# Broadcasting the mLSTM gate rows by matmul instead of by DMA through HBM

### What does this kernel compute?

```python
def step(carry, inp):
    C, n, m = carry
    qc, kc, vc, lic, lfc = inp
    b = jnp.cumsum(lfc, axis=-1)
    a = b + m[..., None]
    dmat = jnp.where(tri, b[..., :, None] - b[..., None, :] + lic[..., None, :], NEG_INF)
    m_t = jnp.maximum(a, jnp.max(dmat, axis=-1))
    sc = jnp.einsum('bhtd,bhsd->bhts', qc, kc) * jnp.exp(dmat - m_t[..., None])
    inter = jnp.exp(a - m_t)
    num = (jnp.einsum('bhts,bhsv->bhtv', sc, vc)
           + inter[..., None] * jnp.einsum('bhtd,bhdv->bhtv', qc, C))
...
```

### What was edited?

The two rows no longer go through HBM. For each head TensorE multiplies a selector (ones in row h, zeros in the other three) with the four rows of `rows`, two matmuls of 512 columns for each of the two rows, into the PSUM buffers of the transposes, as two more turns in their order ("MB" and "IB"). For head 0 this stands between the transposes of the gates and those of k; for the others after groups 34 and 35 of the 48 groups in the head before. VectorE then reads the row from PSUM in the same mask addition and the same scaling of q. SyncE's waits, stores and loads for the rows are gone, and the waits on the scaled q are now on the "IB" buffer being free.

```diff
--- before.py
+++ after.py
@@ -1508,18 +1508,14 @@
         axj = {}
         for h in range(HEADS):
             if h == 0:
-                for key in (("VT0", 0), ("COLS", 0), ("KT", 0), ("VT1", 0)):
+                for key in (("VT0", 0), ("COLS", 0), ("MB", 0), ("IB", 0), ("KT", 0), ("VT1", 0)):
                     axj[key] = len(axj)
             for key in (("HT0", h), ("HT1", h)):
                 axj[key] = len(axj)
             if h < HEADS - 1:
-                for key in (("KT", h + 1), ("VT0", h + 1), ("VT1", h + 1)):
+                for key in (("MB", h + 1), ("IB", h + 1), ("KT", h + 1), ("VT0", h + 1), ("VT1", h + 1)):
                     axj[key] = len(axj)
         s_cst1 = sem("s_cst1")
-        s_rows_out = sem("s_rows_out")
-        s_decay_row = sem("s_decay_row")
-        s_scale_row = sem("s_scale_row")
-        q_scaled = sem("q_scaled")
         m_scaled = sem("m_scaled")
         g_act = sem("g_act")
         g_dve = sem("g_dve")
@@ -1599,6 +1595,15 @@
                 ins = pe.matmul(o[:, i:i + TB], cb(CB_SELH + h, HEADS), gdc[:, :], start=True, stop=True)
             ins.then_inc(ax_pe, 1)
 
+        def pe_rows(pe, h, which):
+            key = (("MB", "IB")[which], h)
+            o = ax_take(pe, key)
+            r = 32 * which
+            for t in range(2):
+                ins = pe.matmul(o[:, t * HALF:(t + 1) * HALF], cst[r:r + HEADS, (CB_SELH + h) * P:(CB_SELH + h + 1) * P],
+                                rows[r:r + HEADS, t * HALF:(t + 1) * HALF], start=True, stop=True)
+            ins.then_inc(ax_pe, 1)
+
         def pe_KT(pe, h):
             pe.wait_ge(m_silu, 2 * h + 2)
             pe_turn(pe, ("KT", h), lambda i: km[:, i * P:(i + 1) * P])
@@ -1616,7 +1621,7 @@
         def pe_ST(pe, h, c):
             a = TB * h + c
             if c == 0:
-                for key in ("KT", "VT0", "VT1"):
+                for key in ("IB", "KT", "VT0", "VT1"):
                     ax_evacuated(pe, (key, h))
             if a:
                 pe.wait_ge(sct_done, a)
@@ -1627,7 +1632,7 @@
             if c == 0:
                 ax_evacuated(pe, ("VT1", h))
                 ax_evacuated(pe, ("VT0", h))
-                pe.wait_ge(q_scaled, h + 1)
+                ax_evacuated(pe, ("IB", h))
                 if h == 0:
                     pe.wait_ge(v_ones, 1)
             if a >= 2:
@@ -1655,7 +1660,7 @@
             return kind, (h if t < 2 else h + 1), k
 
         EARLY_CAT = 6
-        HT_AT, KT_AT, VT_AT = 29, 38, 42
+        HT_AT, MB_AT, IB_AT, KT_AT, VT_AT = 29, 34, 35, 38, 42
 
         def pe_layer1(pe):
             pe.wait_ge(s_cst1, 16)
@@ -1671,6 +1676,8 @@
                     if kind == "v1" and k == 3:
                         pe_VT1(pe, 0, 0)
             pe_cols(pe)
+            pe_rows(pe, 0, 0)
+            pe_rows(pe, 0, 1)
             pe_KT(pe, 0)
             pe_VT1(pe, 0, 1)
             for h in range(HEADS):
@@ -1689,6 +1696,8 @@
                     pe_mix1_group(pe, *side1(h, G))
                     if G == HT_AT:
                         pe_HT(pe, h)
+                    if G in (MB_AT, IB_AT):
+                        pe_rows(pe, h + 1, (MB_AT, IB_AT).index(G))
                     if G == KT_AT:
                         pe_KT(pe, h + 1)
                     if G == VT_AT:
@@ -1711,7 +1720,7 @@
             if h:
                 act.wait_ge(st_done, TB * h)
                 if m == 0:
-                    act.wait_ge(q_scaled, h)
+                    ax_evacuated(act, ("IB", h - 1))
                 else:
                     ax_evacuated(act, ("KT", h - 1))
             base = PC_MCONV + 5 * (HEADS * m + h)
@@ -1912,14 +1921,20 @@
             dve.memset(mden[:, 0:1], 0.0).then_inc(g_ready, 1)
 
         def dve_MB(dve, h):
+            src = ax_full(dve, ("MB", h))
+            if h:
+                dve.wait_ge(sct_done, TB * h)
             mask = cb(CB_MASK_ST).rearrange("p (a t) -> p a t", a=1).to_broadcast([P, TB, P])
-            dve.wait_ge(s_decay_row, 16 * (h + 1))
-            dve.tensor_tensor(dm[:, :, :], dm[:, :, :], mask, ALU.add).then_inc(d_in, 1)
+            ax_done(dve.tensor_tensor(dm[:, :, :], three(src), mask, ALU.add), ("MB", h))
+            ax_evacuated(dve, ("MB", h))
+            dve.memset(mden[:, 0:1], 0.0).then_inc(d_in, 1)
 
         def dve_IB(dve, h):
+            src = ax_full(dve, ("IB", h))
             dve.wait_ge(m_silu, 2 * h + 2)
-            dve.wait_ge(s_scale_row, 16 * (h + 1))
-            dve.scalar_tensor_tensor(qs[:, :], qm[:, :], MSCALE, qs[:, :], ALU.mult, ALU.mult).then_inc(q_scaled, 1)
+            if h:
+                dve.wait_ge(num_done, TB * h)
+            ax_done(dve.scalar_tensor_tensor(qs[:, :], qm[:, :], MSCALE, src, ALU.mult, ALU.mult), ("IB", h))
 
         def dve_sct(dve, h, c):
             a = TB * h + c
@@ -2023,29 +2038,9 @@
             dve_out(dve, 1, XA)
             dve_ffn(dve, 1)
 
-        def sp_rows(sp, h):
-
-            sp.wait_ge(s_rows_out, 32)
-            if h:
-                sp.wait_ge(sct_done, TB * h)
-                sp.wait_ge(num_done, TB * h)
-            else:
-                sp.wait_ge(ax_pe, axj["COLS", 0] + 1)
-            sp.dma_start(dm[:, :, :].rearrange("p c t -> p (c t)"), scratch[KC, h:h + 1, :].to_broadcast([P, S])).then_inc(s_decay_row, 16)
-            sp.dma_start(qs[:, :], scratch[KC, 32 + h:33 + h, :].to_broadcast([P, S])).then_inc(s_scale_row, 16)
-
         def sp_layer1(sp):
             sp.dma_start(cst[:, :], consts[1, :, P:(1 + N_CB) * P]).then_inc(s_cst1, 16)
             for n in range(T_MIX1, T_OUT1 + 4):
-                if n == tile1("o0", 0) + 4:
-                    sp.wait_ge(g_ready, 1)
-                    sp.wait_ge(g_act, 4)
-                    sp.dma_start(scratch[KC, 0:HEADS, :], rows[0:HEADS, :]).then_inc(s_rows_out, 16)
-                    sp.dma_start(scratch[KC, 32:32 + HEADS, :], rows[32:32 + HEADS, :]).then_inc(s_rows_out, 16)
-                    sp_rows(sp, 0)
-                for h in range(1, HEADS):
-                    if n == tile1("q", h) + 4:
-                        sp_rows(sp, h)
                 sp_load(sp, n, n)
 
             sp.wait_ge(ax_pe, len(axj))
...
```

More of the change, by code:

```diff
@@ L2243 @@
     args = [nc.dram_tensor(k, a.shape, mybir.dt.from_np(a.dtype), kind="ExternalInput").ap() for k, a in arrays.items()]
-    scratch = nc.dram_tensor("scratch", (KC + 1, P, S), F32).ap()
+    scratch = nc.dram_tensor("scratch", (KC, P, S), F32).ap()
     out = nc.dram_tensor("y_t", (KC, P, S), F32, kind="ExternalOutput").ap()
```

### What does the profiler show before the change?

How to read it: one execution, slowest core, us unless ns; L and a number is a source line. 1 busy time by engine, 2 the same in 40 slices (tenths; PEclk the granted TensorE clock), 3 DMA queues, 4 the chain that set the end, 5 groups by cost and what they waited for, 6 DMA issues and landing times.

```text
span 2401.8 us, 27066 instructions
## 1 busy us (share of the span) xinstructions
PE 2323.1 (97%) x10536; PEld 1891.1 (79%) x10536; DVE 1251.2 (52%) x1200; ACT 570.7 (24%) x853; POOL 904.4 (38%) x401
## 2 busy tenths in 40 slices
PE   7799999999999999999889999989999999999999
PEld 5577767888888888888767788778888888888887
DVE  5566685265555555544752441453455555445555
ACT  4355433121111111111323333331211111111110
POOL 2112134544344444434542222337344444343433
PEclk9899999999999999999988999999999999999999
DMA  4111103111111111111211111121111111111111
GB/s 168 29 45 44 32 27 111 47 45 49 48 52 44 52 44 51 45 52 49 105 44 36 62 53 37 52 105 53 44 44 53 44 51 46 52 44 52 44 53 79
DMA packets 36901, 131.32 MB, mean 55 GB/s; under 512 B 4568, under 2 KB 4952, under 8 KB 36832
## 3 DMA queue, kind: packets, MB, share of 16 engines
q1 hardware_dynamic: 34384, 121.72, 15.8%
q10 hardware_dynamic: 2448, 8.65, 0.9%
HBM read 117.73 MB, written 8.42 MB: 53 GB/s over the span
## 4 chain that ended last, share of the span: by engine, by line
PE 91%; DVE 4%; ACT 2%; POOL 1%; issue 1%; DMA 0%; SPq 0%; ACTq 0%; DVEq 0%; POOLq 0%
PE pj L1242 40%; PE dn L1262 19%; PE pj L324 17%; PE pj L303 6%; PE dn L630 1%; PE pj L654 1%; POOL ssum L388 1%; PE dn L1609 1%; PE pj L640 1%; PE dn L1637 1%; PE pj L462 1%; PE dn L1646 1%; PE dn L1640 1%; PE dn L1623 0%; PE dn L351 0%
## 5 line engine op out<-in xcount | busy, mean ns | idle before, releaser
L1437 POOL TENSOR_TENSOR w_hi<-w_raw,ones 128x1024 fp32r<-128x1024 f32 x188 | 361.0, 1920 | 1453.8 <-PE pj L1242 574.4
L1439 POOL TENSOR_TENSOR w_lo<-w_raw,w_hi 128x1024 fp32r<-128x1024 f32 x188 | 476.0, 2532 | 14.8
L1307 DVE SCALAR_TENSOR_TENSOR ffn_y<-ffn_h,params,ffn_y 128x1024 f32<-128x1024 f32 x176 | 314.6, 1788 | 120.7 <-ACT ffn_y L1315 111.5
L1315 ACT ACTIVATE ffn_y<-ffn_h,params 128x1024 f32<-128x1024 f32 x88 | 109.6, 1245 | 885.3 <-DVE ffn_h L1296 885.3
L1296 DVE TENSOR_TENSOR ffn_h<-pj,rms_bc 128x1024 f32<-128x1024 f32 x88 | 107.7, 1224 | 372.1 <-PE pj L1242 346.5
L1356 DVE TENSOR_TENSOR res<-dn,res 128x1024 f32<-128x1024 f32 x176 | 215.2, 1223 | 152.2 <-PE dn L1262 152.2
L1242 PE MATMUL pj<-xa_hi,w_hi 128*128 128x512 f32 x704 | 217.8, 391 | 0.0
L1242 PE MATMUL pj<-xa_lo,w_hi 128*128 128x512 f32 x704 | 217.4, 390 | 0.0
L1242 PE MATMUL pj<-xa_hi,w_lo 128*128 128x512 f32 x704 | 217.2, 390 | 0.0
L1242 PE MATMUL pj<-xb_hi,w_hi 128*128 128x512 f32 x704 | 217.1, 389 | 0.0
L1242 PE MATMUL pj<-xb_lo,w_hi 128*128 128x512 f32 x704 | 216.8, 389 | 0.0
(11 more groups left out here) (253 smaller groups left out, 3280.2 us busy)
## 6 DMA issues: line engine op xcount, KB each, us to landing
w_raw<-weights SPq DMA_DIRECT2D x189, 512.0 KB, 3.5
x_first<-x_t SPq DMA_DIRECT2D x8, 512.0 KB, 8.5
res<-x_t SPq DMA_DIRECT2D x8, 512.0 KB, 7.3
scratch<-res ACTq DMA_DIRECT2D x8, 512.0 KB, 2.6
res<-scratch SPq DMA_DIRECT2D x8, 512.0 KB, 6.5
y_t<-res ACTq DMA_DIRECT2D x8, 512.0 KB, 2.6
q_turned<-q_raw SPq DMA_DIRECT2D x16, 128.0 KB, 2.3
k_turned<-k_raw SPq DMA_DIRECT2D x16, 128.0 KB, 2.3
```

What stands on the lines that cost most here:

```text
L1307: dve.scalar_tensor_tensor(y[:, :], h[:, SH - lag:SH - lag + S], f.tap(j, m, q), y[:, :], ALU.mult, ALU.add).then_inc(taps[f.l], 1)
L1315: act.activation(f.y[m][:, :], f.h[m][:, SH:SH + S], ACT.Identity, bias=f.tap(j, m, 3), scale=f.tap(j, m, 2)).then_inc(center[f.l], 1)
L1437: pool.tensor_tensor(whi[:, w, :], raw[:, r, :], ones[:, 0:1].to_broadcast([P, D]), ALU.mult).then_inc(w_high, 1)
L1439: pool.tensor_tensor(wlo[:, w, :], raw[:, r, :], whi[:, w, :].bitcast(F32), ALU.subtract).then_inc(w_ready, 1)
```

### How long did it take before?

| | before |
|---|---|
| time, median of 3 | 2404.32 us (2403.97 to 2404.45) |
| the profiled execution: time, span | 2403.97 us, 2401.8 us |
| PE busy | 2323.1 us (97%) |
| DVE busy | 1251.2 us (52%) |
| ACT busy | 570.7 us (24%) |
| POOL busy | 904.4 us (38%) |
| chain that ended last: PE, DVE, ACT | 91%, 4%, 2% |
| 16 DMA engines, queue of the loads | 15.8% |

### Faster or slower?

New time over old: 1.0067, so slower.

| | before | after |
|---|---|---|
| median of four executions | 2404.29 us | 2418.93 us |
| all executions taken | 2403.97 to 2404.45 us | 2416.93 to 2427.37 us |
| ratio after / before (95% interval) | | 1.0067 (1.0053 to 1.0082) |
| span of the profiled execution | 2401.8 us | 2420.4 us |

The ratio rests on twenty executions of the changed kernel, whose mean is 2420.5 us: 16 us or 0.7% slower, and scattered over 10 us where four of before lay within half a microsecond.

The account below looks back on a forecast made before the run. The prediction took TensorE to set the end, busy 97% of the span. Six broadcasts in heads 1 to 3 (10.8 us) plus head 0 (1.5 us) gave 12.3 us, 0.5% slower: 2416.6 us, between 2412.5 and 2420.0.

Parts of the forecast that it names:

- Nothing comes back in heads 1 to 3: Heads 1 to 3: row DMA was hidden between projections, so removing it saves nothing and six broadcasts lie on the path in full.
- 1.8 us for one broadcast, 10.8 us for six: Heads 1 to 3: each broadcast costs TensorE about 1.8 us, from four record starts 0.47 us apart; six add 10.8 us.
- The clock: Heads 1 to 3: the sum has no term for a clock change; only head 0 was given a slow clock.
- Head 0 loses 1.5 us, as the transposes of k and v stand behind both broadcasts: Head 0: v's transposes end some 7 us later, scores about 3 us; a lifted clock might gain 1 us; taken as +1.5 us.
- The way to a time that isn't slower: Head 0's 4.20 us wait and slow clock go, later broadcasts fall into k and v waits: near 2403 us; faster 0.02.

### Why was the prediction wrong?

The prediction had the direction and the chief cause: TensorE sets the end, the DMA was hidden in heads 1 to 3, and work moved to TensorE there is paid in full. It gave 2416.6 us with an upper bound of 2420.0, and the executions' mean was 2420.5 us, 16 us over the kernel before instead of 12.3. The step that failed is that TensorE keeps its higher clock through heads 1 to 3: a fall of the clock there had no term in the sum, and it cost 6.4 and 4.8 us in the two traces of the changed kernel. The main cause of the measured outcome is the six broadcasts of heads 1 to 3: two of them made the stretch from one head's results to the next head's scores (the hand-over) 4.2 us longer (32.1 to 36.3 us) wherever the clock stayed up, 12.5 us over the three. With the rows of these heads loaded by DMA as before, and only head 0 by matmul, the hand-overs took 32.1 us again and the kernel 2406.36 us. The steps, one by one:

- *Nothing comes back in heads 1 to 3.* Right. Before, TensorE's matmuls had no wait for the rows there (the 0.30 us named as their stop ahead of k's transposes was idle time of the weight loads alone), and in the changed kernel VectorE, ScalarE and GpSimd did the same work in these stretches with TensorE longer by the broadcasts.
- *1.8 us for one broadcast, 10.8 us for six.* Too small: 2.1 us each, 12.5 us for six. The estimate took four times the 0.47 us between the starts of the records of a one-row broadcast, 1.9 us, and rounded it down. It left out the products on either side, which are 0.1 us slower each; the next projection starts 1.91 us after the broadcast's start, behind the one-row broadcast of the kernel before (1219.56 to 1221.47 us below) as behind the new ones. With the contraction widened to all 128 partitions, one broadcast cost 1.7 us, so part of the price belongs to the four-row form.
- *The clock.* This step was missing, and it is the larger error. The prediction took the higher clock for granted in heads 1 to 3. In two traces of the changed kernel, TensorE's granted clock fell from 2.4 to 1.2 GHz behind a broadcast in three of six hand-overs, for 3.4 us in one and some 10 us in the two others, losing 1.6 to 4.8 us each time: 6.4 us in one execution and 4.8 us in the other. No wait of TensorE stands between the start of these hand-overs and the fall: in the worst it was busy 39.78 of 41.10 us, and the missing 1.32 us, its wait for v, come behind the fall. The Trainium skill, "TensorE: Matmul & The Clock Gate", Part 1 (The HAM clock gate), says that activity of TensorE releases its throttle and that idleness brings it back; here the clock fell while the records show TensorE at work, so the measurement decides. The kernel before had shown the same once, right behind the one-row broadcast that the prediction took its price from (timeline of TensorE):

```profile
1219.56 1.98 PE L351 MATMUL dn<-sq_tmp,ones 1*128 1x512 f32 x4
1221.47 0.73 PE L324 MATMUL pj<-xb_hi,w_hi 128*128 128x512 f32 x2
...
1223.44 1.05 PE L324 MATMUL pj<-xb_hi,w_hi 128*128 128x512 f32 x2
```

The next projection's products take 1.05 us there, with no wait in between. All the kernels measured here hold this one-row broadcast unchanged, and the same fall stands right behind it in six of eight traces. What bears out the few rows as the cause: with lone four-row broadcasts, at the changed kernel's places or further apart, five of nine hand-overs show a fall; with the same matmuls over 128 partitions none of six do; with the rows loaded by DMA none of six; with the two four-row broadcasts back to back none of three. These are few stretches of a chance event, and three of the six with 128 partitions have their broadcasts back to back, so the link is likely and not proven; that the pair back to back keeps the clock up may be chance. Why few rows should matter to the clock stays open. The times of the changed kernel's executions go with the clock too: at a mean granted clock of 0.979 they took 2425.0 to 2427.4 us, at 0.984 2417.6 to 2418.0 us. Some scatter has another source: VectorE's work on the gates ahead of head 0 left TensorE waiting 9.8 us instead of 4.2 us in two of the eight traces, the second of the changed kernel among them. That work stands ahead of every broadcast in the program; neither of the two traces of kernels with DMA in heads 1 to 3 shows the longer wait, and what brings it about is open.
- *Head 0 loses 1.5 us, as the transposes of k and v stand behind both broadcasts.* Wrong in sign, though the prediction allowed for a gain of 1 us if the clock came back sooner. It took the broadcasts one after the other, at 3.2 us each; both together took 3.94 us at the lower clock, since one contracts over partitions 0 to 3 and the other over 32 to 35, and such matmuls ran side by side. Issued back to back in heads 1 to 3 too, two took 1.92 us, the time of one, and the kernel 2411.55 us; with all 128 partitions in both, and back to back, they took 1.71 us each again and the kernel 2416.55 us. So, counted from v's first transposes, the later ones ended 4.8 us later than before and not 7, and the scores started 1.1 us later and not 3. The clock was back sooner, and head 0 was 0.94 us shorter.
- *The way to a time that isn't slower: head 0's wait of 4.20 us goes, with it the slow clock after it, and the later broadcasts fall into waits that TensorE has anyway.* Its first half came true and is the gain in head 0. The second half did not happen: the waits for v stayed at 1.32 us in each hand-over, behind the broadcasts.

In the execution that lost 6.4 us to the clock, 12.5 us of broadcasts and this 6.4 us, less 0.94 us in head 0, make 18 of the 18.6 us by which its span is longer than before. The errors in the price of a broadcast (1.7 us too little) and in head 0 (2.4 us too much) nearly cancel: without the clock the sum would be 11.6 us, close to the forecast partly by luck. The twenty executions lost 16 us on the mean, which leaves 4.6 us for the clock and for whatever else differs, such as the gates; how it divides isn't known, as only two of the changed kernel's executions have a trace.

With head 0 alone by matmul the kernel was not faster than before: ratio 1.0011 (1.0001 to 1.0020). Its trace has the heads 0.9 us earlier and the loss behind the third hand-over; that remainder is not explained.

### What carries over to other kernels?

Moving a small transfer from a hidden DMA to the engine that sets the end costs its full time there, and the price includes the switch into and out of it and what it does to that engine's clock: look at the granted clock behind the nearest instruction of the same shape, not only at its spacing. If a broadcast by matmul is wanted, put two that contract over different 32-partition strips back to back: here that cut the cost of a pair from 4.2 us to 2.0 us and left the clock alone in the three hand-overs seen. Executions that scatter more than before are a sign to read the clock stretch by stretch, and the waits outside the change too: here a longer wait ahead of head 0, in two traces of eight, is another source.

### What was not expected of the hardware?

- Two float32 matmul pairs, one over partitions 0 to 3 and one over 32 to 35, took 1.92 us together; one pair took 1.91 us.
- A lone pair over four partitions took 2.1 us in a stream of full-row projections, a pair over 128 partitions 1.7 us.
- The clock fell to 1.2 GHz behind lone four-row pairs with no idle time of TensorE before the fall (0.88 granted over a stretch of 41.10 us), in five stretches of nine, and did not over 128 partitions (1.00 in six stretches, three of them with the pairs back to back).
